# Where the splits of the streamed weights stand in the order of two engines, and how the last unit arrives, in an eight-core decoder trunk

## The edit

`AHEAD` becomes a list with one number for each of the 44 past units: 20 of them now stand one unit ahead, 13 two and 11 three, where all stood three. (A split that follows closely on the last past unit stands where it stood.) The last unit, the eighth of `out1`, comes in two transfers of 1024 columns each with a semaphore of its own; TensorE waits for the second ahead of its last row block. In `end`, VectorE no longer adds the two columns of sums of squares: TensorE multiplies each by the same 128 x 128 matrix and adds them in PSUM.

```diff
-AHEAD = 3
+AHEAD = (
+    1, 1, 2, 1, 1, 1, 1, 1, 1, 3, 1, 1, 1, 1, 1, 3, 2, 2, 1, 1, 2, 2,
+    2, 2, 3, 2, 2, 1, 1, 1, 1, 1, 3, 3, 3, 2, 3, 3, 3, 3, 3, 2, 2, 2,
+)
...
 for _m, _u in enumerate(SPLIT):
-    SPLIT_AT.setdefault(max(_units[max(0, _u - AHEAD)], _units[SPLIT[_m - 1]] + 1 if _m else 0), []).append(_u)
+    SPLIT_AT.setdefault(max(_units[max(0, _u - AHEAD[_m])], _units[SPLIT[_m - 1]] + 1 if _m else 0), []).append(_u)
...
-                sp.dma_start(raw[:, u % SLOTS], t[SOURCE[u][0]][SOURCE[u][1]]).then_inc(landed[u % SLOTS], 16)
+                if u < N_UNITS - 1:
+                    sp.dma_start(raw[:, u % SLOTS], t[SOURCE[u][0]][SOURCE[u][1]]).then_inc(landed[u % SLOTS], 16)
+            u, cut = N_UNITS - 1, UNIT // 2
+            source = t[SOURCE[u][0]][SOURCE[u][1]]
+            sp.dma_start(raw[:, u % SLOTS, 0:cut], source[:, 0:cut]).then_inc(landed[u % SLOTS], 16)
+            sp.dma_start(raw[:, u % SLOTS, cut:UNIT], source[:, cut:UNIT]).then_inc(S("last_landed"), 16)
...
-                    if p:
-                        sg(add(small[:, 18:19], small[:, 16:17], small[:, 17:18]), "o_total")
...
+                    if name == "out1" and kt == KT - 1:
+                        pe.wait_ge(S("last_landed"), 16)
...
-                pe.wait_ge(S("o_total"), 1)
-                mm(ps[:, 7, 0:1], same, small[:, 18:19]).then_inc(side_done[7], 1)
+                for p in range(2):
+                    pe.wait_ge(S("o_squared"), p + 1)
+                    ins = mm(ps[:, 7, 0:1], same, small[:, 16 + p:17 + p], p == 0, p == 1)
+                ins.then_inc(side_done[7], 1)
```

More of the change, by code:

```diff
@@ L298 @@
 SPLIT = [u for u, (kind, _, _, _) in enumerate(STREAM) if kind == "past"]
+assert len(SPLIT) == len(AHEAD)
 SPLIT_NO = {u: m for m, u in enumerate(SPLIT)}
```

## The computation

```python
h = rmsnorm(x, norm_pre[l])
p = split_cols(h @ w_in[l])                      # 15 column groups for the branches A to E
oa, ... = s5_branch(...)                         # A: diagonal complex state
ob, hs = hgrn2_branch(...)                       # B
oc, gs = gla_branch(...)                         # C
od, ... = rglru_branch(...)                      # D: convolution and scan
oe = mem_attend(p["e_q"], mem_k[l], mem_v[l])    # E: attention into the memory
branches = jnp.stack([oa * silu(p["a_g"]), ..., oe * silu(p["e_g"])], axis=2)
pb = jnp.einsum("ntcw,cwd->ntcd", branches, w_branch[l])
gate = jax.nn.sigmoid(h @ w_merge[l]).reshape(n, t, N_BRANCH, D_MODEL)
merged = jnp.einsum("ntcd,ntcd->ntd", gate, pb)
x = x + rmsnorm(merged @ w_out[l], norm_post[l])
```

## Where the time went without the edit

| | us |
|---|---|
| median of 2 runs | 954.39 (953.87 to 954.92) |
| the profiled execution, its own time | 885.98 |
| its span, slowest core (core 2) | 884.0 |
| spans of the 8 cores | 873.9 to 884.0 |
| TensorE busy | 789.1 (89%) |
| VectorE busy | 376.6 (43%) |
| ScalarE busy | 258.3 (29%) |

### Profiler output for the unedited kernel

How to read it: one execution, slowest core, us unless ns; L and a number is a source line. 1 busy time by engine, 2 the same in 40 slices (tenths; PEclk the granted TensorE clock), 3 DMA queues, 4 the chain that set the end, 5 groups by cost and what they waited for, 6 DMA issues and landing times.

```text
span 884.0 us, 12682 instructions; the slowest of 8 cores (873.9 to 884.0 us)
## 1 busy us (share of the span) xinstructions
PE 789.1 (89%) x5256; PEld 472.4 (53%) x5256; DVE 376.6 (43%) x721; ACT 258.3 (29%) x385; POOL 152.4 (17%) x280
## 2 busy tenths in 40 slices
PE   2689998899799998879999999988999999997775
PEld 1147763484465565346676655665466655763211
DVE  2832321353656638157464422441358232652201
ACT  3423110012222212035344444342436124531010
POOL 3274410208696400020000010000000000000000
PEclk9799999999899999989999999999999999999999
DMA  9999999999999999999999999999999999999994
GB/s 272 332 335 335 330 341 325 337 339 324 341 324 330 336 337 333 339 330 334 332 335 332 335 335 332 337 333 337 279 328 318 338 338 337 311 335 329 311 332 169
DMA packets 41432, 287.42 MB, mean 325 GB/s; under 512 B 4984, under 2 KB 5304, under 8 KB 7456
## 3 DMA queue, kind: packets, MB, share of 16 engines
q1 hardware_dynamic: 38592, 277.40, 94.4%
q0 software_dynamic: 2496, 8.96, 3.1%
q10 hardware_dynamic: 288, 0.26, 0.1%
HBM read 283.62 MB, written 2.98 MB: 324 GB/s over the span
## 4 chain that ended last, share of the span: by engine, by line
PE 56%; DMA 36%; ACT 3%; issue 2%; DVE 1%; SPq 0%; DVEq 0%; ACTq 0%
PE ps L1579 54%; DMA raw<-in_w 32%; DMA raw<-in_w_core 3%; ACT w_hi L816 2%; DMA out_hg_p<-g_v 1%; DVE raw_lo L1115 1%; PE ps L1798 1%; PE ps L1902 1%; PE ps L1705 0%; ACT L1035 0%; ACT a_wb L816 0%; PE ps L1905 0%; ACT L816 0%; SPq L634 0%; DVE a_cis L1121 0%
## 5 line engine op out<-in xcount | busy, mean ns | idle before, releaser
L1579 PE MATMUL ps<-raw,h_own 128*36 128x512 f32 (+1 forms) x1152 | 261.2, 592 | 13.7 <-DMA raw<-in_w 7.2
L1115 DVE TENSOR_TENSOR raw_lo<-raw,w_hi 128x1024 fp32r<-128x1024 f32 x88 | 108.8, 1277 | 208.6 <-ACT w_hi L816 208.5
L1579 PE MATMUL ps<-h_hi,w_hi 128*128 128x260 f32 x704 | 179.3, 293 | 12.7 <-ACT w_hi L816 12.7
L1579 PE MATMUL ps<-h_lo,w_hi 128*128 128x260 f32 x704 | 174.2, 287 | 0.0
L1579 PEld LDWEIGHTS ps<-h_hi,w_hi 128*128 128x128 f32 x704 | 135.7, 193 | 40.2 <-issue 40.0
L1579 PEld LDWEIGHTS ps<-raw,h_own 128*36 128x36 f32 x1152 | 62.8, 114 | 158.7 <-issue 131.3
L1579 PEld LDWEIGHTS ps<-h_lo,w_hi 128*128 128x128 f32 x704 | 135.6, 193 | 0.2
L816 ACT ACTIVATE w_hi<-raw 128x1024 fp32r<-128x1024 f32 x88 | 88.0, 1049 | 148.7 <-DMA raw<-in_w 148.7
L1579 PE MATMUL ps<-h_hi,raw_lo 128*128 128x260 f32 x704 | 91.3, 282 | 0.0
L1579 PEld LDWEIGHTS ps<-h_hi,raw_lo 128*128 128x128 f32 x704 | 87.3, 188 | 0.0
L1579 PE MATMUL ps<-raw,shelf 128*64 128x512 f32 x256 | 60.9, 614 | 1.5 <-issue 1.5
(11 more groups left out here) (344 smaller groups left out, 818.4 us busy)
## 6 DMA issues: line engine op xcount, KB each, us to landing
raw<-in_w SPq DMA_DIRECT2D x220, 1024.0 KB, 16.9
raw<-in_w_core SPq DMA_DIRECT2D x42, 1024.0 KB, 21.7
late<-in_x SPq DMA_DIRECT2D x4, 520.0 KB, 8.6
mem<-in_mem POOLq DMA_DIRECT2D x2, 1024.0 KB, 18.7
a_lam<-in_d_w POOLq DMA_DIRECT2D x1, 1024.0 KB, 12.1
gates<-in_a_c POOLq DMA_DIRECT2D x1, 512.0 KB, 10.4
gates<-in_a_b POOLq DMA_DIRECT2D x1, 512.0 KB, 10.8
late<-in_gla POOLq DMA_DIRECT2D x1, 512.0 KB, 10.6
```

The source lines that it names most:

```text
L1115: return dve.tensor_tensor(out, a, b, ALU.subtract)
L1579: return pe.matmul(out, a, b, start=start, stop=stop)
```

## A guess before measuring

DMA engines and TensorE (89%) were taken to limit each other by turns; 1 us at the end plus 2.5 us from bandwidth dips made 3.5 us, giving 951 us, 945.5 to 956 in 8 of 10, within 2% at 0.96.

## Timing with the edit

The kernel now needs 0.77% more time.

| | us |
|---|---|
| the changed kernel, median of 12 runs | 893.32 |
| the kernel before, median of 11 runs | 886.57 |
| ratio, changed to before | 1.0077, 95% interval 1.0055 to 1.0099 |
| the profiled execution after, its own time | 895.14 |
| spans of the 8 cores after | 886.9 to 893.3 |

The kernel became slower by 0.77%, some 6.8 us. Of the kernel before, the two runs that the prediction started from (954.39 us) fell in a slower state, while its other nine lie between 885 and 892 us, so the sizes are judged by the ratio, which leaves such runs out.

A forecast was written before the change was run, and what follows sets the result against it.

The forecast's parts named there:

- 1 us at the end: Last unit: 0.98 us from four matmuls fewer, 0.2 to 0.3 from the DVE sum dropped, some 0.2 taken back.
- 2.5 us from shorter holds on ScalarE and VectorE: Past units: splits fewer units ahead hold ACT less, recovering a third of 8 us lost in bandwidth dips.
- the rival: Some 20 past units' splits come late, 1.06 us each, a third tells: 7 us less 1, about 960 us; chance unstated.
- the waits were taken as mostly slack: TensorE's 12.7 us for w_hi, about as much for stages and tables: much is DMA-filled slack, only bandwidth dips count.
- 0.2 us that a second transfer takes back: Last unit in halves: the second transfer's fixed part may take back some 0.2 us of the end's gain.
- a third of 8 us in the dips: Slices at 279, 311, 318 GB/s lose 6.4 us against 335, a further one 1.6; a third recovered, 2.5 us.

## Review

### Why the prediction was wrong

The prediction was a gain of 3.5 us: 1 us at the end and 2.5 us from shorter holds on ScalarE and VectorE. The kernel took 893.32 us against 886.57 before, ratio 1.0077 with an interval from 1.0055 to 1.0099. Its direction was wrong. Its level, 951 us, was wrong for another reason besides: the gain was laid onto 954.39 us, the median of two runs, where eleven have one of 886.57. As a ratio the forecast was 0.9964, and its range 0.9907 to 1.0017.

**The main cause.** Three of the 44 splits, those of the past units bi3, bi5 and bi6, were moved from three units ahead to two, and with that each came to stand behind one step of gate arithmetic in the order of ScalarE and VectorE. Moved alone, with everything else as before, they made the kernel slower by 7.4 us (ratio 1.0084, interval 1.0041 to 1.0127). Put back in the changed kernel, they brought it to 1.0004 of the time before (0.9972 to 1.0037). In the trace of core 2 ScalarE made bi3's high halves at 677.50 us and not at 672.16, behind an absolute value, a table load of 1.28 us and four exponentials, where its margin to TensorE had been 2.1 us, while TensorE's waits for high halves between 660 and 800 us grew from 1.5 to 7.2 us on one core, with 1.4 us for a low half on top.

**The step that failed: a split that comes late was put at nothing.** The sum had a gain for splits that stand later and no cost, although the text said that one unit ahead a split can come late; a cost stood in the rival alone, at 1.06 us a split. It thought of the distance in units. But what lies between two units in the order of ScalarE and VectorE is side steps of very different length. To pass an own unit that does not end a panel costs them nothing, since they do nothing for it; to pass a gate step cost bi3 5.3 us. The Trainium skill, page "TensorE: Matmul & The Clock Gate", section "Architectural detail: the array is 16× 32×32, not 1× 128×128", says that ScalarE and VectorE work strictly in the order of their queue. The trace agrees: the high halves of bi3 start only as the last gate operation ends. And the table load in the gate step is 1.28 us here. The page "ScalarE: Activation LUTs" of the Trainium skill, section "What ACT_TABLE_LOAD costs", gives 1283 ns for the load and about 1380 ns of drain besides. The trace agrees on the load; the drain is not seen in the trace, as the activation before ends at 674.21 us, the load starts at 674.23, and the next activation starts at 675.52.

**The second step that failed: the waits were taken as mostly slack, over the whole kernel alike.** In some stretches they are. The longest new wait, 8.3 us for the low half of ck2 near 300 us (VectorE made it behind the sums of branch A), was made up by TensorE within four past units: in the kernel before it began one of them 1.2 us after its landing, so there it lived on landings. Without that wait the changed kernel stood at 1.0055 (1.0038 to 1.0072) in place of 1.0077 (1.0055 to 1.0099), some 2 us by the middle values, though the intervals overlap. A gate step like that of bi3 cost nothing at the past unit bf1, near 575 us: there ScalarE was through with it before the unit had landed. From bi2 to bi7, between 665 and 785 us, it is otherwise: before the change these units had lain 3.6 to 10.1 us in their slots when TensorE began them, so TensorE was the limit, and what it lost from bi2 to bi7, 9.5 us (median of the cores), it kept. Then the ring was full behind it: the DMA engines were busy at a share of 0.52 from 790 to 800 us, where they had 0.99 before, and landings fell from 2.5 us behind to 10.4. The last stretch lives on landings, so there was nothing to give it back.

**The rival named in the prediction had the right direction and the wrong places.** It was that splits one unit ahead come late, a third of 20 at 1.06 us each, 7 us in all, less 1 at the end. The size was near (6 us against 6.8), but by luck: the splits that count were not among those 20, as they stand two ahead, and it was three that cost some 2 to 5 us each and not seven at 1.

**The clock made the waits dearer.** At the end of a wait for bi3's high half of 3.2 us, TensorE's granted clock on core 1 fell to 0.50, the lower of its two levels (1.2 of 2.4 GHz), for about 3 us. Windows of core 1 of the changed kernel (busy time of the engines, then the clock, DMA share, GB/s):

```profile
678.00:680.00 2.00, 0.00 (x0) 0.00 (x0) 0.80 (x1) 2.00 (x4) 0.00 (x0) 0.93 0.89 283
680.00:682.00 2.00, 1.74 (x8) 1.77 (x9) 2.00 (x5) 1.06 (x2) 0.00 (x0) 0.50 1.02 352
682.00:684.00 2.00, 2.00 (x14) 2.00 (x14) 2.00 (x7) 0.00 (x0) 0.00 (x0) 0.72 1.07 336
684.00:686.00 2.00, 2.00 (x19) 2.00 (x18) 1.97 (x3) 0.00 (x0) 0.00 (x0) 1.00 0.92 295
```

From the first to the last start, bi3's 48 matmuls took 7.23 us in the median of the cores and 5.75 before; six of eight cores were over 6 us. This, 1.5 us by these durations and 1.9 by the growth of TensorE's lag over bi3, is no wait in any list. The Trainium skill, "TensorE: Matmul & The Clock Gate", section "HAM oscillation — how this bites in real kernels", describes kernels in which waits between groups of matmuls bring the clock down; the trace agrees.

**The end: right mechanism, about the right size.** The prediction took 1 us for the last unit in two transfers and the sum on TensorE. With the end alone changed the ratio was 0.9996 (0.9976 to 1.0016), an interval too wide to tell 1 us from nothing. The traces are finer. The last own matmul ended 1.98 us after the last byte with the old end and 1.22 with the new one at full clock, 0.8 us less where the prediction had 0.98, and the sum on TensorE gave 0.17 us. For its 0.2 us that a second transfer takes back no run has a figure: the last byte came 5.38, 5.70 and 6.10 us after the third unit from the end in three traces with one transfer, and 5.41 to 6.36 in five with two. So the end hides no part of the loss that the three splits alone make. In the one trace of the whole change five cores ran the last units at half clock, 1.7 us longer, in that of the end alone one did, and in one of three with the old end one core did too; whether the new end makes that likelier was not settled.

**The recovered bandwidth.** The prediction took a third of 8 us in the dips as gain. One dip did go (slice 29, 279 to 333 GB/s), and others came for it. With the three splits put back, the rest of the new distances and the new end together gave 1.0004 (0.9972 to 1.0037): neither a gain nor a loss that can be measured, though TensorE's waits for high and low halves still came to 31.6 us on the slowest core, against 12.7 before.

### What to carry to other kernels

Measure how far ahead preparatory work stands by what the preparing engine does in between, and not in units of the consumer: one place further back can be nothing or 5 us. Before work is moved later, read for each stretch how long its data had lain ready: where the consumer lives on landings, a late helper costs little and the next wait gives it back; where data lies for long (here 4 to 10 us), the consumer is the limit and each wait stays to the end, and then fills the ring and stops the transfers too. How far a helper may move there is told by its own margin, from the end of its work to the consumer's start: 2.1 us at bi3, whose data had lain 7.5. A table of "same instruction, after minus before" down the trace finds such places at once, where totals of waits point to the longest one, which here was worth 2 us of 6.8.

### What the runs showed of the hardware

- A wait of TensorE can cost more than its length. After one of 3.2 us core 1 stood at a granted clock of 0.50 for some 3 us, and 48 matmuls took 7.23 in place of 5.75 us in the median. The length alone does not decide it: of waits of 2.4 us at the same place, core 2 kept 1.00 and cores 6 and 7 fell to 0.50; with the three splits alone core 6 kept 1.00 after 3.2 us.
- Cutting the last 1 MB in two took 0.76 us off the work behind its last byte (1.98 to 1.22 us at full clock). The time of the last byte itself spread by 0.7 us from trace to trace with one transfer and by 1 us with two, so no cost of the second transfer can be told.
